# Block 2's long convolution: decay loads and half of the stores on other queues and places, the first filter's last layer before the last quarter of the projection

### What is the reference?

```python
def hyena_filters(...):                      # h: (2048, order 2, direction 2, 512)
    h = jnp.sin(freq * (z @ w1 + b1))
    h = jnp.sin(freq * (h @ w2 + b2))
    h = jnp.sin(freq * (h @ w3 + b3))
    h = (h @ w_proj).reshape(L, HYENA_ORDER, N_DIRECTIONS, HYENA_WIDTH)
    decay = jnp.exp(-t * jnp.abs(deltas)[None, :])
    return h * decay[:, None, None, :]

def fft_conv(u, k_f, d):
    u_f = jnp.fft.rfft(uf, n=2 * L, axis=1)
    y = jnp.fft.irfft(u_f * k_f[None], n=2 * L, axis=1)[:, :L]
    return (y + uf * d.astype(jnp.float32)).astype(u.dtype)

def hybrid_layer(x, ...):
    p = jnp.einsum('bld,dk->blk', rms_norm_2(x, pre_g), w_in)
    hy = short_conv(p[..., :HYENA_IN], conv_w, conv_b)       # v and two gates
    k_f = two_sided_spectrum(hyena_filters(...))
    y = v
    for o in range(HYENA_ORDER):
        y = gates[o] * fft_conv(y, k_f[:, o], hyena_d[o])
    ...
```

### What was edited?

Half of each decay array (groups 4 to 7, 1 MB) of jobs 1 to 7 goes into the tile AD in one transfer, issued once the stores from AD have landed and before the stores of `binv`. Two of the four stores of `binv` are issued by SyncE ahead of the loads of hy_dd. The last layer of filter 0 and its product with the decay move from the last turn to a place before the last quarter of the last column tile; turn 10 moves ahead of the third quarter; decay groups 4 to 7 of job 0 are loaded ahead of the first input.

```diff
     L.slots.append(("turn", 11))
+    L.slots.remove(("turn", 10))
+    at = next(k for k, s in enumerate(L.slots) if s[0] == "p" and s[2:] == (11, 2))
+    L.slots[at:at + 1] = [("turn", 10), L.slots[at], ("filter",)]
...
         elif s[0] == "taps" and s[1] == 11:
+            hy_dec_load(e, c, 0, range(4, 8))
             e.wait_ge(*L.taps[11, 2])
             hy_u_load(e, c, 0)
-            hy_dec_load(e, c, 0, range(4, 8))
...
+        elif s[0] == "filter":
+            hy_filter_values(e, c, 0)
...
+        elif s[0] == "filter":
+            hy_filter(e, c, 0)
         elif s[0] == "turn":
             n = s[1]
-            if n == 11:
-                hy_filter(e, c, 0)
...
+    L.b_st2 = dsig("b_shuffle_st_sp", L.ld)
+    L.dec2_ld = dsig("hy_dec_high_ld", L.gen_ld)
...
-        if n >= 4:
-            e.wait_ge(*c.by_dve["kg", (n - 4) // 8, (n - 4) % 8])
+        if i or g >= 4:
+            e.wait_ge(*c.by_dve["kg", max(i - 1, 0), g - 4 if not i else g + 4 if i == 1 else g])
...
+    def dec_high_load(i):
+
+        e.wait_ge(*L.a_st[i - 1, 3])
+        cs = slice(JOBS[i][1] * 128, (JOBS[i][1] + 1) * 128)
+        e.dma_start(L.AD[:, 16:32, :], A["k_dec"][:, 16:32, cs]).then_inc(*L.dec2_ld.up(i))
+
+    def b_store(i):
+        if i:
+            for g in range(4):
+                e.wait_ge(*L.b_ld[g][i - 1])
+        for g in range(2, 4):
+            e.wait_ge(*c.by_act["bi", i, 2 * g + 1])
+            hy_b_store(e, c, i, g, L.b_st2)
...
-    dec_load(1, range(8))
+    dec_load(1, range(4))
+    dec_high_load(1)
     k_load(1)
     for i in range(8):
         if i == 7:
             o2_more_loads(e, c)
+            b_store(7)
+            o2_last_loads(e, c)
...
+        if i < 6:
+            dec_high_load(i + 2)
         if i < 7:
+            b_store(i)
             d_load(i + 1)
         if i:
             e.wait_ge(*L.pe["ainv", i - 1, 3])
-        e.wait_ge(*L.b_st[i, 3])
+        hy_b_stored(e, c, i)
...
         if i < 6:
-            dec_load(i + 2, range(4, 8))
             k_load(i + 2)
...
+def hy_b_store(e, c, i, g, done):
+    L = c.hy
+    e.dma_start(L.SH[2][8 * g:8 * g + 8, :, :].rearrange("b q n -> q b n"), L.AK[:, 8 * g:8 * g + 8, :]).then_inc(*done.up((i, g)))
+
+
+def hy_b_stored(e, c, i):
+
+    L = c.hy
+    e.wait_ge(*L.b_st[i, 1])
+    e.wait_ge(*L.b_st2[i, 3])
...
-            for g in range(4):
+            for g in range(2):
                 e.wait_ge(*c.by_act["bi", i, 2 * g + 1])
-                e.dma_start(L.SH[2][8 * g:8 * g + 8, :, :].rearrange("b q n -> q b n"), L.AK[:, 8 * g:8 * g + 8, :]).then_inc(*L.b_st.up((i, g)))
+                hy_b_store(e, c, i, g, L.b_st)
...
+def hy_filter_values(e, c, i):
+
+    L = c.hy
+    for g in range(8):
+        n = 8 * i + g
+        e.wait_ge(*(L.dec2_ld[i] if i and g >= 4 else L.dec_ld[n % 4][n]))
+        decay = flat(L.AD[:, 4 * g:4 * g + 4, :]) if i and g >= 4 else L.DEC[n % 4]
+        e.wait_ge(*L.pe["kg", i, g])
+        e.tensor_tensor(flat(L.KT[:, 4 * g:4 * g + 4, :]), c.banks["kg", i, g][:, :], decay, ALU.mult) \
+            .then_inc(*c.by_dve.up(("kg", i, g)))
...
         elif name == "da":
             if i:
                 e.wait_ge(*L.a_st[i - 1, 3])
+                e.wait_ge(*c.by_dve["kg", i, 7])
...
+def o2_last_loads(e, c):
+
+    L, H = c.b2, c.hy
     e.wait_ge(*H.prod[7, 7])
     for k in range(6, 8):
         o2_weights(e, c, k)
```

More of the change, by code:

```diff
@@ L1945, in ak_free @@
             if i >= 2:
-                e.wait_ge(*L.b_st[i - 2, 3])
+                hy_b_stored(e, c, i - 2)
             elif i == 1:
@@ L1951, in ak_free @@
             if i == 7:
-                e.wait_ge(*L.b_st[6, 3])
+                hy_b_stored(e, c, 6)
     def phase(name, i):
@@ L2016, in hy_act @@
     hy_phases(phase)
+def hy_filter_values(e, c, i):
[7 more added lines that the diff above has]
+            .then_inc(*c.by_dve.up(("kg", i, g)))
+        if g == 0:
+            e.wait_ge(*c.by_dve["kg", i, 0])
+            e.wait_ge(*L.dr_ld[i])
+            e.tensor_tensor(L.KT[0:1, 0, :], L.KT[0:1, 0, :], L.dr[0:1, i % 2, :], ALU.add).then_inc(*L.dr_add.up(i))
 def hy_dve(e, c):
@@ L2022, in phase @@
         od, ch = JOBS[i]
[L2023 to L2035, removed]
+        if name == "kgen" and i:
+            e.wait_ge(*L.pe["ks", i - 1, 7])
+            hy_filter_values(e, c, i)
         elif name == "da":
@@ L2229, in o2_sp @@
     e.wait_ge(*H.pe["binv", 7, 7])
-    e.wait_ge(*H.b_st[7, 3])
+    hy_b_stored(e, c, 7)
     for r in range(2):
```

### What does the profiler show before the change?

One profiled execution on the slowest core, in us unless ns is written; L12 is line 12 of the kernel. 1 busy time (PEld: TensorE's weight loads), 2 busy tenths in 40 slices (PEclk: granted clock), 3 DMA queues, 4 the chain that ended last, 5 costly groups with the idle time before them and its releaser, 6 DMA issues.

```text
span 4722.9 us, 63239 instructions
## 1 busy us (share of the span) xinstructions
PE 4349.0 (92%) x24884; PEld 3517.8 (74%) x24884; DVE 2815.4 (60%) x3855; ACT 1816.7 (38%) x3254; POOL 1127.9 (24%) x733
## 2 busy tenths in 40 slices
PE   7999999999899899999797879899999999888689
PEld 4888888889788677887575658777877777766467
DVE  5688888852666531244454457567475675477666
ACT  5111111111666511122332326555464564366453
POOL 2111111110433211110011012255454443233212
PEclk9999999999999999999898989999999999999799
DMA  4111111124444411113877682344443434443563
GB/s 164 49 49 54 59 52 52 55 70 137 151 132 125 147 39 61 57 63 121 263 245 243 217 296 76 112 127 135 130 124 119 132 111 131 137 118 105 178 201 136
DMA packets 640607, 587.20 MB, mean 124 GB/s; under 512 B 60780, under 2 KB 551088, under 8 KB 635322
## 3 DMA queue, kind: packets, MB, share of 16 engines
q1 hardware_dynamic: 574350, 488.53, 33.6%
q10 hardware_dynamic: 65964, 94.62, 5.6%
HBM read 403.16 MB, written 179.90 MB: 123 GB/s over the span
## 4 chain that ended last, share of the span: by engine, by line
PE 73%; DVE 8%; DMA 7%; ACT 6%; issue 3%; SPq 2%; ACTq 1%; POOL 0%; DVEq 0%; POOLq 0%
PE ps L227 10%; PE ps L226 10%; PE ps L228 10%; PE ps L252 3%; PE ps L251 3%; PE ps L253 3%; PE ps L3580 2%; PE ps L3581 2%; PE ps L3582 2%; DMA sh<-hy_ak 2%; PE ps L3701 1%; DVE rec_x L3314 1%; DMA hy_dec<-in_k_dec 1%; PE ps L239 1%; PE ps L240 1%
## 5 line engine op out<-in xcount | busy, mean ns | idle before, releaser
L226 PE MATMUL ps<-hh,wsplit 128*128 128x512 f32 x2048 | 818.0, 399 | 8.2 <-DVE hl L1380 4.3
L227 PE MATMUL ps<-hl,wsplit 128*128 128x512 f32 x2048 | 814.0, 397 | 0.0
L228 PE MATMUL ps<-hh,wsplit 128*128 128x512 f32 x2048 | 808.7, 395 | 0.0
L956 DVE SCALAR_TENSOR_TENSOR conv_acc<-conv_in,pcol,conv_acc 128x1024 f32<-128x1024 f32 x480 | 687.8, 1433 | 14.8
L218 POOL TENSOR_TENSOR wsplit<-wraw,wsplit 128x1024 fp32r<-128x1024 f32 x72 | 201.7, 2812 | 1350.0 <-ACT wsplit L213 1350.0
L2798 POOL TENSOR_TENSOR w<-w_raw,w 128x1024 fp32r<-128x1024 f32 x144 | 352.9, 2456 | 648.5 <-ACT w L2792 648.3
L226 PEld LDWEIGHTS ps<-hh,wsplit 128*128 128x128 f32 x2048 | 386.8, 189 | 110.2 <-issue 7.5
L227 PEld LDWEIGHTS ps<-hl,wsplit 128*128 128x128 f32 x2048 | 389.6, 190 | 93.3 <-issue 4.3
L228 PEld LDWEIGHTS ps<-hh,wsplit 128*128 128x128 f32 x2048 | 385.5, 188 | 87.9
L3580 PE MATMUL ps<-h_hi,w 128*128 128x512 f32 x896 | 376.5, 420 | 4.4 <-DVE h_lo L3368 4.4
L3581 PE MATMUL ps<-h_lo,w 128*128 128x512 f32 x896 | 358.6, 400 | 0.0
(11 more groups left out here) (389 smaller groups left out, 9393.6 us busy)
## 6 DMA issues: line engine op xcount, KB each, us to landing
w_raw<-in_w_in SPq DMA_DIRECT2D x144, 512.0 KB, 4.3
wraw<-in_w_in SPq DMA_DIRECT2D x72, 512.0 KB, 3.9
sh<-hy_ak ACTq DMA_DIRECT2D x64, 512.0 KB, 4.9
g_tiles<-b_ost SPq DMA_DIRECT2D x80, 256.0 KB, 3.3
wo_raw<-in_w_out SPq DMA_DIRECT2D x32, 512.0 KB, 5.7
hy_dec<-in_k_dec SPq DMA_DIRECT2D x64, 256.0 KB, 7.6
sh<-hy_ad ACTq DMA_DIRECT2D x32, 512.0 KB, 4.5
hy_kt<-sh SPq DMA_DIRECT2D x32, 512.0 KB, 8.4
```

The lines of the kernel that those rows point to most:

```text
L226: e.matmul(p[:, :], wh, c.HH[tb][:, k, :], start=k == 0, stop=False)
L227: e.matmul(p[:, :], wh, c.HL[tb][:, k, :], start=False, stop=False)
L228: t = e.matmul(p[:, :], wl, c.HH[tb][:, k, :], start=False, stop=k == 7)
L956: e.scalar_tensor_tensor(v, a[:, h * 1024 + j:(h + 1) * 1024 + j], c.convw(j, ch), v, ALU.mult, ALU.add) \
```

### How fast was the old version?

| | before |
|---|---|
| time, median of 3 | 4719.05 us (4711.85 to 4719.07) |
| the profiled execution's own time | 4724.7 us |
| its span | 4722.9 us |
| TensorE matmul busy | 4349.0 us (92%) |
| VectorE, ScalarE, GpSimd busy | 2815.4, 1816.7, 1127.9 us |
| chain that ended last | PE 73%, DVE 8%, DMA 7%, ACT 6% |
| window 2390 to 2460: TensorE busy, DMA share | 63.22 of 70 us, 0.78 |

### Did it help?

The edit hardly moved the run time (-0.35%).

| | before | after |
|---|---|---|
| time, median of 7 | 4719.05 us (4711.85 to 4727.99) | 4702.33 us (4695.01 to 4707.80) |
| ratio | | 0.9965, 95% interval 0.9954 to 0.9976 |
| span of the profiled execution | 4722.9 us | 4706.0 us |

A forecast was written before the change was run, and what follows sets the result against it. In block 2's convolution TensorE, the busiest engine, was taken to wait on transfers each round. Terms of 33 us in six rounds, 4 at the entry and 2 at the stage's end sum to 39: 4719 - 39 = 4680 us, range 4662 to 4705.

The forecast's parts named there:

- The wait for decay in six rounds: In block 2's convolution, loading the decay half before the stores ends TensorE's wait: 4 to 7 us a round, 33 us.
- The start and the length of the last inverse: After the filter's products in a round, the inverse needs the read back, which was put at 2417.5 to 2421.
- the 2 us at the end: At the stage's end, four stores took 9.61 us to issue on ScalarE's queue; two queues give 2 us.
- The entry: At the first filter, the wait for decay moves under the column tile, but much returns later: 4 us net gain.
- The 14.42 us: At the entry, the first filter's wait for decay, claimed to move under the column tile: 14.42 us.
- the later taps: At the entry, taps after the filter's values and later loads return much of the wait in the following 13.91 us.

### Why was the prediction right in its direction and wrong in its size?

**The main cause.** The kernel is faster because the upper half of the decay no longer comes behind the read back of hy_t in SyncE's queue. With the early decay alone the kernel took 4687.15 us (ratio 0.9935, interval 0.9921 to 0.9948); with the two other parts and without the early decay, 4713.85 us (0.9985). The whole change, 4702.33 us (0.9965), keeps about half of what its first part gives. Beside the early decay the two other parts cost time: with all stores of the inverse on one queue again the kernel took 4692.79 us (0.9941), with the first filter back at its old place 4693.85 us (0.9952, an interval that overlaps that of the whole change). So the second queue's loss is shown, and the earlier filter's is likely.

**The wait for decay in six rounds, forecast at 33 us.** A round runs from one binv, the first half of a job's inverse, to the next. With the early decay alone the six rounds from the first binv to the seventh took 389.4 us against 421.9 us before, 32.5 us less. In the whole change they took 396.4 us, 25.5 us less. So the term was mis-sized for the kernel that it was meant for. The 25.5 us have three parts. Counted from each round's binv, the last inverse (ainv, its second half) started 30.6 us earlier in six rounds together, close to the forecast. It then took 15.1 us more than before. And the rest of the rounds was 10.0 us shorter, 9.3 us of it less waiting for hy_u, which the prediction didn't have. With the upper half of the decay loaded late again this wait was 15.9 us, as before; by what way the early decay shortens it no run shows.

**The start and the length of the last inverse.** For the second job's round the prediction put the last inverse at 2417.5 to 2421 us; before, it started at 2425.00 us. It started at 2420.86 us, and its binv had started 0.6 us earlier than before: the slow edge of that range. The step that failed in the rounds is what came next. By counting only how much earlier the inverse starts, the prediction took it to be as long as before, 7.0 us, and it took 9.72 us: TensorE had stood 5.13 us, and the granted clock was 0.50 (1.2 GHz) in the stretch of 2421 to 2425 us. Over six rounds the inverses took 57.2 us instead of 6 x 7.03 = 42.2 us, 15 us. Before, the second half of the filter's first transform step had paid for its own stand in the same way (0.50 and 0.74 in the two stretches): these matmuls took 57.0 us in six rounds and 42.9 us after. So the low clock cost about as much before as after, 14.1 against 15.1 us. The change turned stands of 35.1 us in all into stands of 30.6 us at another place, and kept the low clock behind them. When 4.48 us of zero matmuls were put into the stand, the inverse started 33.0 us after its round's binv instead of 34.0 and took 7.03 us, and the kernel took 4687.27 us instead of 4702.33 us. That shows what the low clock behind the stands cost; the two kernels were timed on different chips, each against the kernel before on its own (ratios 0.9932 and 0.9965). The Trainium skill, "TensorE: Matmul & The Clock Gate", "What's actually happening", says that the slow state is the default and that activity lifts it; the trace agrees, with 0.50 after a stand and 1.00 through the filler.

**The second queue, taken as neutral in the rounds and worth 2 us at the end.** With all four stores on ScalarE's queue again the kernel took 4692.79 us (0.9941, 0.9926 to 0.9956), faster than the change by some 10 us. Half of the stores on SyncE sent the read back out 0.9 us sooner after binv on the mean of six rounds (22.3 us against 23.2 us with one queue), but it landed 0.9 us later (33.7 us against 32.8 us). Both the stores and the 2 MB of hy_dd go through one SyncE program in order (hy_dd is the next job's input behind its first transform step), the decay's 1 MB ahead of them, and in the second job's round the read back was issued 0.10 us after the last hy_dd load. What the second queue did remove is ScalarE's 9.33 us of issuing and with it a stand of 3.95 us ahead of the filter (in the kernel before these waits for ScalarE were 10.1 us in all). TensorE then arrived early at the read back and stood there 5.13 us in one piece, with the low clock behind it; with one queue it stood 21.9 us in the rounds instead of 30.6 us, and its inverses took 48.7 us instead of 57.2 us, while the filter's last layers took 49.5 us instead of 44.3 us. From the seventh binv to the start of the output projection it took 85.0 us against 85.5 us before, so of the 2 us at the end 0.5 us were there. The Trainium skill, "DMA: Bandwidth & Descriptors", "Queues, rings and completion order", says that the queues of SyncE and ScalarE are rings on the same 16 engines. The trace is in keeping with it: in the five stretches of 4 us from 2400 to 2420 us their busy share was 0.93 to 1.15 after and 0.94 to 1.15 before, so another queue had little bandwidth to find.

**The bytes ahead of the read back.** They explain where the inverse starts. With the hy_dd loads issued behind the read back, and the same bytes moved, the read back landed 28.8 us after its binv instead of 33.7 us, the inverse started at 29.0 us instead of 34.0 us and took 7.11 us, and the kernel took 4683.31 us (0.9923, 0.9908 to 0.9938). The six rounds took 365.4 us against 396.4 us, though waits for hy_u grew from 6.5 to 18.1 us in them; the stretch behind them took 92.8 us instead of 85.0 us, and there the last job waits 11.9 us for hy_dd instead of 4.7 us.

**The entry, forecast to gain 4 us net.** It lost 3.0 us (118.0 us against 115.0 us from the load of hy_wk to the first binv). The 14.42 us that the prediction called a wait is the time of the decay's last transfer; TensorE itself stood 6.88 us for the product made with it. That stand went, and the filter's first transform step ended some 3 us earlier, so that its four stores went out at 2251.18 us instead of 2254.22 us. The gain was lost behind them. The prediction had named the reason, that the later taps push back the large spectrum load (issued at 2243.28 us, before at 2232.53) and the first input (2239.41, before 2228.98), but took it for a part of the gain. The large load and the second input's load (2244.22 to its landing at 2260.23 us, before 2233.95 to 2250.83) now run beside the stores: the DMA engines' busy share from 2246 to 2252 and from 2252 to 2258 us was 1.04 and 0.94 instead of 0.51 and 0.49, each store took 8.1 to 11.6 us from issue to landing instead of 2.7 to 5.2 us, and the read of hy_kt behind them went out at 2264.22 us instead of 2261.24 us. The first spectrum, which reads hy_kt, started 1.1 us later than before, after a stand of 18.08 us instead of 13.91 us. The trace names no releaser for that stand, but in the program the spectrum waits only for this read, the large load and a free bank. The large load had landed at 2255.59 us, 20.5 us before the spectrum's start, and the last copy out of a bank had ended by 2258.65 us, so the read is what is left. With the filter back at its old place the read went out 7.1 us after the first of the stores, as before (7.0 us; 13.0 us after the change), and the entry took 115.9 us. A second, smaller loss was not foreseen: job 1's decay comes as one 1 MB transfer that lands at 2296.88 us, and the filter's first transform step stands 1.94 us for the product made with it.

**The sum.** Forecast were 33 us in the rounds, 4 at the entry and 2 at the end, 39 us. The traces show 25.5 - 3.0 + 0.5 = 23.0 us up to the output projection. The profiled execution lost 6.5 us behind it and gained 0.4 us ahead of the stage: 16.9 us, as its span says. The measured 16.7 us is the difference of two medians whose runs spread over 13 and 16 us; whether the 6.5 us are scatter of these two executions or belong to the change was not tried. The range of that unchanged part over the eight kernels (1893.9 to 1902.2 us) speaks for scatter but doesn't prove it.

### What carries over to other kernels?

Taking the last wait of a group away is worth what the next one leaves: ask when the next operand lands and what stands ahead of it in its queue, and count the slow stretch behind each stand, which goes with the stand to its new place. Try the parts of a change one by one, since here one part alone gave nearly twice the whole. When work moves earlier, ask which transfers it will then run beside: here the first filter's stores ran into two loads and lost all that had been gained. Before more queues are opened, look whether the engines behind them have room; a change of order in one queue (the read back ahead of loads that aren't needed yet) gave 19 us where a second queue cost 10.

### What did the runs show of the hardware?

- A stand of 4.2 to 6.5 us was followed by 16 matmuls (128x512, fp32) in 8.7 to 10.1 us instead of 7.03 us. Twenty bf16 matmuls of zeros in each of these stands, 4.48 us of work that nobody needs, made the kernel 15 us faster.
- An engine that issues transfers can be held by it: four stores of 512 KB in runs of 512 bytes kept ScalarE from 2392.24 to 2401.57 us, while the hy_dd loads were issued by SyncE at the same time (10.60 us for four). In the kernel before, where the first hy_dd load went out 1.37 us after the first store, the same four stores took 4.28 us to issue.
- In one round a stand of 3.95 us ahead of the filter's last layer left the inverse at 7.03 us, where one of 5.13 us right ahead of it made it 9.72 us. The filter's layer then paid: 49.5 us instead of 44.3 us in six rounds.
- Four stores landed 2.7 to 5.2 us after their issue with the DMA engines about half busy (0.51 and 0.49), and 8.1 to 11.6 us with two loads beside them (1.04 and 0.94).
